# Tile 0's q, k, v, dt and z from rows without the norm's factor, weights in parts in the order of use, sixteen short passes ahead

## The chip, the core and the metric

The kernel runs on one NeuronCore of a Trainium2 chip. The metric is the device time of one execution in microseconds (us); the kernel before takes 754.74 us in the median of three runs (754.73 to 756.13). The core has five engines, each with its own queue of instructions that it works off in order: TensorE (PE, and PEld for its weight loads), VectorE (DVE), ScalarE (ACT), GpSimd (POOL) and SyncE (SP), which here issues most of the DMAs. Engines wait for each other by semaphores.

## The reference

One decoder layer: 1024 prompt tokens of 1024 channels and 8 sample tokens. Everything is float32.

```python
xn = rms_norm(x, w['norm1'])
proj = xn @ w['w_in']
q, k, v, z, xbc, dt_raw = jnp.split(proj, [Q_END, K_END, V_END, Z_END, XBC_END], axis=-1)
q = rope(rms_norm(q...), pos); k = rope(rms_norm(k...), pos)
attn = swa_banded(q, k, v, w['sinks'])
ssm  = ssd_mixer(z, xbc, dt_raw, ...)     # conv of width 4, SiLU, chunked scan, gate by silu(z)
h = x + concat(attn, ssm) @ w['w_out']
out = h + hier_moe(rms_norm(h, w['norm2']), ...)   # 32 experts, top 2 in the top group
```

The change touches only the first two lines, for the first 128 tokens. `rms_norm` multiplies each token's row by one number, `rsqrt(mean(x*x) + eps)`, and each channel by `norm1`. The token's number can be put on the row before the product with `w_in`, or on the product's row after it.

## The kernel before

Tokens are worked in eight tiles of 128, then the eight sample tokens, then the experts. Each engine has its own program; the order on each is the order of the code, written by hand. `now(eng, names, tile)` makes an engine wait until the named step of that tile is done, `last` until that of the tile before is.

Ahead of tile 0's body stands a start that only it has. SP queues the loads. Two copies of the tile's rows come: `x[0]` with tokens on partitions, from which ACT takes the sum of squares, and `x_chan[0]` (the buffer is called `mix_back` in the profile) with channels on partitions, which DVE multiplies by `norm1`. POOL makes `rstd`, the token's factor, from the sum of squares (L1550, L1552). PE spreads `rstd` over partitions (L1837), DVE multiplies `x_chan` by it into `xT[0]` (`tT` in the profile, L1067), and PE projects in this order: q (512 columns, L1740), k, v and dt (264 columns, L1740), xbc in two halves (L1780), the turned keys and queries (L1849 to L1856), and z (512 columns, L1740). A float32 matmul is two passes, and the profile lists each pass.

What the other engines do with it: ACT copies q, k, v, dt out of PSUM (L630 to L641), takes `a_neg = exp(a_log)` (L724) and the softplus of dt (L659, L661). DVE first negates `a_neg` (L1069, a wait on ACT), then works on dt and on the squares of q and k (L913 to L932); POOL makes their factors; DVE norms and rotates q and k (L939 to L959), does the conv of xbc's first half (L1083), copies the running sums and the turned q and k (`dve_keys`, L1091 to L1102), does the conv of the second half (L1083), and then begins tile 0's body: scores from PSUM (L1116), their maximum (L1124 to L1129), after ACT's exponentials the probabilities (L1132 to L1137), and the masked decay `m` (L1147), which PE waits for at L1900.

PE's tile body is: scores (L1874), q of the next tile (L1740), B against C and the turned xbc (L1881, L1883), k, v, dt of the next (L1740), a part of its xbc (L1780), the probabilities turned (L1895), the scan's products (L1900 to L1913), the rest of the next xbc, its keys, and its z.

Of the kernel before, what the change touches and what calls it, by code (L numbers as in the profile page):

```python
# [134 lines left out]
def layer_kernel(nc, I, O):  # L135
    with ExitStack() as ctx:
# [247 lines left out]
        def _(sp):  # L384
# [15 lines left out]
            sp.sem_inc(x_in[0], 16)  # L400
            sp.dma_start(x[0][:, :], flat_x[0:P, :]).then_inc(first_in, 16)
            sp.dma_start(par[:, :], I["parameters"]).then_inc(first_in, 16)
            sp.dma_start(con[:, 0:P], I["constants"][:, 0:P]).then_inc(first_in, 16)
            sp.dma_start(x_chan[0][:, :, :], I["x_prompt_by_channel"][0]).then_inc(x_in[0], 16)
            sp.dma_start(rope[0][:, :], I["rope"][0:P, :]).then_inc(x_in[0], 16)
            for half in range(2):
                kk = slice(half * KC // 2, (half + 1) * KC // 2)
                sp.dma_start(w_in[:, kk, 0:Q_END], w_rows[:, kk, 0:Q_END]).then_inc((w_q, late_in)[half], 16)
# [1811 lines left out]
```

## Time and profile before

| | |
|---|---|
| median of three runs | 754.74 us |
| the profiled execution | 755.83 us, of which the span of its instructions is 754.0 us |
| PE busy | 724.4 us, 96% of the span |
| DVE, ACT, POOL busy | 494.9, 272.3, 250.8 us |

Busy shares are over the whole span, and a PE that waits for little is not a PE whose start could not be earlier. The first tile's start is 46 us long (until PE begins the scores of tile 0), and the change lies wholly in it. There, the order in which the queues are worked off tells more than the shares: an engine's row carries its start, its length and, in brackets, how long the engine sat idle before it and what ended that.

### The profile page before, as it was taken

What the parts mean: (1) busy time and instruction counts of PE and PEld (TensorE: products, weight loads), DVE (VectorE), ACT (ScalarE), POOL (GpSimd) and SP (SyncE); (2) the same over time, 40 slices, a digit from 0 to 9 for tenths busy, and PEclk for the clock granted to TensorE, in tenths of its full rate; (3) what the DMA queues carried; (4) which work ended last, traced back from release to release, by engine and by line L of the source; (5) the groups of instructions that cost most, each with busy time, mean ns of one, the idle gap of its engine ahead of it and who ended that gap; (6) DMA issues with size and microseconds to landing.
All of it is one profiled execution on the core that took longest, in us unless ns stands there. A gap on an engine that the chain in (4) does not pass through costs nothing. (4 is left out here: it accounts for less than half of the span.)

```text
span 754.0 us, 13069 instructions
## 1 busy us (share of the span) xinstructions
PE 724.4 (96%) x4348; PEld 531.1 (70%) x4348; DVE 494.9 (66%) x1217; ACT 272.3 (36%) x655; POOL 250.8 (33%) x301
## 2 busy tenths in 40 slices
PE   4999999999999999999999999999699999999995
PEld 2958778685877868586546555555588888888884
DVE  2588979798896979889684557645545444444443
ACT  1345354544545454554443233221222222222221
POOL 1244133334413343431220013300345444444432
PEclk9999999999999999999999999999599999999998
DMA  9910301103030191103248778651269999999942
GB/s 307 380 50 1 115 1 59 56 1 114 0 113 0 58 262 53 59 0 96 82 148 283 241 282 289 235 223 57 86 208 337 330 333 324 340 335 332 344 94 41
DMA packets 58860, 125.66 MB, mean 167 GB/s; under 512 B 16188, under 2 KB 28508, under 8 KB 58668
## 3 DMA queue, kind: packets, MB, share of 16 engines
q1 hardware_dynamic: 47284, 99.94, 38.8%
q0 software_dynamic: 9216, 16.81, 9.7%
q10 hardware_dynamic: 2320, 8.42, 2.8%
q8 instruction: 20, 0.33, 0.2%
q14 instruction: 20, 0.16, 0.1%
HBM read 109.88 MB, written 33.12 MB: 190 GB/s over the span
## 5 line engine op out<-in xcount | busy, mean ns | idle before, releaser
L2133 PEld LDWEIGHTS bank<-w_arena 128*128 128x128 f32 x992 | 117.5, 195 | 15.6 <-issue 14.3
L2133 PE MATMUL bank<-w_arena 128*128 128x128 f32 x992 | 117.8, 278 | 0.9 <-ACT w_arena L870 0.9
L1798 PE MATMUL bank<-w_out_sb,mix_back 128*128 128x512 f32 x256 | 114.4, 596 | 0.0
L1798 PEld LDWEIGHTS bank<-w_out_sb,mix_back 128*128 128x128 f32 x256 | 47.0, 190 | 51.0 <-issue 50.9
L1740 PE MATMUL bank<-w_arena,tT 128*128 128x512 f32 (+1 forms) x192 | 73.5, 537 | 1.4 <-DVE tT L1067 1.4
L1740 PE MATMUL bank<-w_arena,xT 128*128 128x512 f32 (+1 forms) x192 | 71.6, 526 | 0.0
L1083 DVE SCALAR_TENSOR_TENSOR cv<-raw,par,cv 128x128 f32<-128x128 f32 x192 | 69.0, 420 | 2.4
L1485 DVE TENSOR_TENSOR w_arena<-w_arena,bank 128x128 f32<-128x128 f32 x32 | 9.2, 288 | 87.9 <-ACT w_arena L875 87.9
L1550 POOL TENSOR_TENSOR stat<-stat,eps 128x1 f32<-128x1 f32 (+4 forms) x35 | 9.6, 273 | 165.5 <-ACT junk L672 92.6
L2139 PE MATMUL bank<-w_arena 128*128 128x512 f32 x124 | 60.6, 611 | 0.7 <-DVE w_arena L1485 0.7
L1740 PEld LDWEIGHTS bank<-w_arena,tT 128*128 128x128 f32 x192 | 36.4, 194 | 33.0 <-issue 31.2
L1780 PEld LDWEIGHTS bank<-xT,w_arena 128*128 128x128 f32 x512 | 58.4, 192 | 0.5
L1780 PEld LDWEIGHTS bank<-tT,w_arena 128*128 128x128 f32 x512 | 58.2, 192 | 0.5 <-ACT qk L630 0.2
L1662 POOL DMA_INDIRECT out_y_prompt<-w_out_sb,idx_out x32 | 51.4, 1607 | 21.2 <-POOL idx_in L1649 12.4
L1780 PE MATMUL bank<-xT,w_arena 128*128 128x128 f32 x512 | 58.5, 275 | 0.0
L1780 PE MATMUL bank<-tT,w_arena 128*128 128x128 f32 x512 | 58.3, 275 | 0.0
L1740 PEld LDWEIGHTS bank<-w_arena,xT 128*128 128x128 f32 x192 | 35.5, 190 | 29.9 <-issue 28.1
L875 ACT ACTIVATE w_arena<-bank 128x128 f32<-128x128 f32 x32 | 8.9, 277 | 92.2 <-PE bank L2133 92.2
L1480 DVE TENSOR_TENSOR w_out_sb<-w_out_sb 32x1024 f32<-32x1024 f32 x32 | 39.1, 1222 | 1.1
L744 ACT ACTIVATE s<-s,top 128x256 f32<-128x256 f32 x64 | 31.6, 494 | 22.1 <-DVE top L1129 22.1
L1552 POOL TENSOR_TENSOR rstd<-stat,neg_half 128x1 f32<-128x1 f32 (+4 forms) x35 | 36.5, 1042 | 5.3 <-issue 0.5
L883 ACT ACTIVATE w_out_sb<-bank,gate_col 128x512 f32<-128x512 f32 x32 | 22.0, 687 | 42.1 <-PE bank L2139 33.8
(325 smaller groups left out, 1206.2 us busy)
## 6 DMA issues: line engine op xcount, KB each, us to landing
w_arena<-in_w_gate SPq DMA_DIRECT2D x31, 512.0 KB, 5.3
w_arena<-in_w_up SPq DMA_DIRECT2D x31, 512.0 KB, 6.2
w_arena<-in_w_down SPq DMA_DIRECT2D x31, 512.0 KB, 9.7
x<-in_x_prompt SPq DMA_DIRECT2D x16, 512.0 KB, 5.3
w_arena<-in_w_in SPq DMA_DIRECT2D x3, 2048.0 KB, 14.6
mix_back<-in_x_prompt_by_channel SPq DMA_DIRECT2D x8, 512.0 KB, 4.0
cum_rows<-cum_dram SPq DMA_DIRECT2D x8, 512.0 KB, 4.4
mix_dram<-mix SPq DMA_DIRECT2D x8, 512.0 KB, 5.1
```

The source lines that it names most:

```text
L744: act.activation(s[:, hh, :], s[:, hh, :], ACT.Exp, bias=top[:, 1, hh:hh + 1], accum_out=top[:, 2, hh:hh + 1])
L883: act.activation(yo[w][:, 0:512], bank[6][:, :], ACT.Copy, scale=gate_col[w][:, 0:1]).then_inc(E_["ya"], 1)
L1083: dve.scalar_tensor_tensor(out=cv[:, c, :], in0=raw[:, c, k:k + P], scalar=conv_w[:, c, k:k + 1], in1=cv[:, c, :], op0=ALU.mult, op1=ALU.add)
L1480: dve.tensor_tensor(decoded[DEC_AT:P, :], decoded[DEC_AT:P, :], yo[w][DEC_AT:P, :], ALU.add).then_inc(E_["dec"], 1)
L1550: pool.tensor_tensor(stat[0:n, col:col + count], stat[0:n, col:col + count], eps[0:n, 0:count], ALU.add)
L1552: pool.tensor_tensor(rstd[0:n, col:col + count], stat[0:n, col:col + count], neg_half[0:n, 0:count], ALU.pow).then_inc(S[done], 1)
L1662: pool.indirect_dma_start(y_prompt, bass.IndirectOffsetOnAxis(ap=idx_out[w][:, :].bitcast(U32), axis=0), out, None, bounds_check=SEQ - 1, ...
L1740: ins = pe.matmul(out, xT[u][:, k, 0:n], w_in[:, k, cols], start=k == 0, stop=k == KC - 1)
L1780: ins = pe.matmul(bank[half][:, c * P:(c + 1) * P], w_in[:, k, at:at + P], xT[u][:, k, :], start=k == 0, stop=k == KC - 1)
L1798: ins = pe.matmul(bank[out_bank(i, c)][:, :], mix_back[tile % 2][:, k, :], w_out[:, k, 512 * c:512 * c + 512], start=k == 0, stop=k == KC - 1)
L2133: ins = pe.matmul(out[:, a * P:(a + 1) * P], gu[:, a, k, :], xgT[w % 2][:, k, :], start=k == 0, stop=k == KC - 1)
L2139: ins = pe.matmul(bank[6 + c][:, :], hidT[w % 2], down[:, 512 * c:512 * c + 512], start=True, stop=True)
```

## The change

PE begins with eight matmuls (sixteen passes) of 128 columns on a buffer that POOL has set to zero. Then it projects q, then k, v and dt, then z, all from `x_chan` times `norm1` without the token's factor; DVE makes that product in four quarters, each with a semaphore count. ACT puts the factor on as the scale of its copies out of PSUM, and its SiLU of z now stands straight behind these copies, with z in PSUM bank 5. Only xbc is still projected from `xT`. In SP's queue `x[0]` and the identity (`con`) stand behind the weights of q, k, v, dt and z; q's weights come in three parts, z's in two, xbc's in four. The overflow experts' semaphores (`V`) are merged into others (`E_`); that part is left out of the diff.

```diff
+            sp.sem_inc(x_in[0], 32)
+            sp.dma_start(par[:, :], I["parameters"]).then_inc(lead_in, 16)
+            sp.dma_start(x_chan[0][:, :, :], I["x_prompt_by_channel"][0]).then_inc(lead_in, 16)
+            part_rows(slice(0, 2), 0, 0, Q_END, w_q)
+            part_rows(slice(2, 4), 0, 0, Q_END, w_q_next)
+            part_rows(slice(4, 8), 0, 0, Q_END, late_in)
             weights(Q_END, Q_END, V_END, w_kv)
             weights(W_DT, XBC_END, IN_DIM, w_kv)
+            part_rows(slice(0, 4), W_Z, V_END, Z_END, w_z)
+            part_rows(slice(4, 8), W_Z, V_END, Z_END, w_z_next)
+            sp.dma_start(x[0][:, :], flat_x[0:P, :]).then_inc(first_in, 16)
+            sp.dma_start(con[:, 0:P], I["constants"][:, 0:P]).then_inc(first_in, 16)
+            for half in range(2):
+                for at, landed in ((0, w_x), (256, w_x_next)):
+                    weights(W_XBC + 512 * half + at, Z_END + 512 * half + at, Z_END + 512 * half + at + 256, landed[half])
+            sp.dma_start(rope[0][:, :], I["rope"][0:P, :]).then_inc(x_in[0], 16)
...
-            act.activation(qk[0:n, 0:8, :].rearrange("p a b -> p (a b)"), bank[0][0:n, :], ACT.Copy).then_inc(S["qe"], 1)
+            act.activation(qk[0:n, 0:8, :].rearrange("p a b -> p (a b)"), bank[0][0:n, :], ACT.Copy, scale=scale).then_inc(S["qe"], 1)
...
-            act.wait_ge(first_in, 48)
+            act.wait_ge(first_in, 32)
             last(act, "xs", 0)
             act.activation(junk[:, :], x[0][:, :], ACT.Square, scale=D ** -0.5, accum_out=stat[:, 0:1]).then_inc(S["ssq"], 1)
-            act_q(act, 0, P)
-            act_kv(act, 0, P)
+            now(act, "xs", 0)
+            act_q(act, 0, P, rstd[:, 0:1])
+            act_kv(act, 0, P, rstd[:, 0:1])
+            now(act, "projz", 0)
+            act.activation(zs[:, :], bank[5][:, :], ACT.Silu, scale=rstd[:, 0:1]).then_inc(S["z"], 1)
+            act.wait_ge(lead_in, 32)
             act.activation(a_neg[:, :], a_neg[:, :], ACT.Exp).then_inc(T["aneg"], 1)
...
             act_raw(act, 0, P, 1)
-            act_z(act, 0, P)
             act_conv(act, 0)
...
-            dve.tensor_tensor(x_chan[0][:, :, :], x_chan[0][:, :, :], norm1[:, :].unsqueeze(2).to_broadcast([P, KC, P]), ALU.mult)
+            for quarter in range(4):
+                kk = slice(2 * quarter, 2 * quarter + 2)
+                dve.tensor_tensor(x_chan[0][:, kk, :], x_chan[0][:, kk, :], norm1[:, kk].unsqueeze(2).to_broadcast([P, 2, P]), ALU.mult).then_inc(head, 1)
...
+            pe.wait_ge(head, 1)
+            for k in range(8):
+                pe.matmul(bank[6][:, 0:P], rstd_row[:, :], rstd_row[:, :], start=True, stop=True)
...
+            quarters = tuple((2 * quarter, head, 2 + quarter) for quarter in range(4))
+            project(pe, 0, bank[0][:, :], P, slice(0, Q_END),
+                    (*quarters, (0, w_q, 16), (2, w_q_next, 16), (KC // 2, late_in, 16)), x_chan[0]).then_inc(S["projq"], 1)
+            project(pe, 0, bank[1][:, 0:W_Z - Q_END], P, slice(Q_END, W_Z), ((0, w_kv, 32),), x_chan[0]).then_inc(S["projk"], 1)
+            project(pe, 0, bank[5][:, :], P, slice(W_Z, W_XBC), ((0, w_z, 16), (KC // 2, w_z_next, 16)), x_chan[0]).then_inc(S["projz"], 1)
+            pe.wait_ge(first_in, 32)
             pe_rstd_row(0, bank[7][:, 2 * P:3 * P]).then_inc(S["xm"], 1)
-            pe_q(pe, 0, 0, P, ((0, w_q, 16), (KC // 2, late_in, 16)))
-            pe_kv(pe, 0, 0, P, ((0, w_kv, 32),))
+            now(pe, "xT", 0)
             for half in range(2):
                 pe.wait_ge(w_x[half], 16)
-                pe_xbc(pe, 0, 0, P, half)
+                pe_xbc(pe, 0, 0, P, half, (0, 1))
+                pe.wait_ge(w_x_next[half], 16)
+                pe_xbc(pe, 0, 0, P, half, (2, 3))
...
             pe_turn_keys(0)
-            pe_z(pe, 0, 0, P, ((0, w_z, 16),))
```

SP's queue at the program's start (names are target and source; `w_arena` holds the weights of `w_in`). Before:

```order
L401 DMA x<-in_x_prompt 128x1024
L402 DMA par<-in_parameters 128x222
L403 DMA con<-in_constants 128x128
L404 DMA mix_back<-in_x_prompt_by_channel 128x1024
L405 DMA rope<-in_rope 128x64
L408 DMA w_arena<-in_w_in 128x4x512 x2
L393 DMA w_arena<-in_w_in 128x8x256
L393 DMA w_arena<-in_w_in 128x8x8
L393 DMA w_arena<-in_w_in 128x8x512
L412 DMA con<-in_constants 128x821
```

And now:

```order
L403 DMA par<-in_parameters 128x222
L404 DMA mix_back<-in_x_prompt_by_channel 128x1024
L400 DMA w_arena<-in_w_in 128x2x512 x2
L400 DMA w_arena<-in_w_in 128x4x512
L392 DMA w_arena<-in_w_in 128x8x256
L392 DMA w_arena<-in_w_in 128x8x8
L400 DMA w_arena<-in_w_in 128x4x512 x2
L412 DMA x<-in_x_prompt 128x1024
L413 DMA con<-in_constants 128x128
L392 DMA w_arena<-in_w_in 128x8x256 x4
L417 DMA rope<-in_rope 128x64
L418 DMA con<-in_constants 128x821
```

`x`, which stood first, now stands behind the weights of q, k, v, dt and z.

ACT's queue from the sum of squares on, with the semaphores that a row waits for. Before:

```order
L721 ACTIVATE junk,stat<-x 128x1024 [waits first_in]
L630 ACTIVATE qk<-bank 128x512 [waits s_qkr,s_projq]
L639 ACTIVATE qk<-bank 128x128 [waits s_dta,s_vc,s_qkr,s_projk]
L640 ACTIVATE v_new<-bank 128x128
L641 ACTIVATE dt<-bank 128x8
L724 ACTIVATE par<-par 128x8
L659 ACTIVATE dt<-dt 128x8 [waits s_dtp]
L661 ACT_TABLE_LOAD
L661 ACTIVATE dt<-dt 128x8
```

And now (`par` is where `a_neg` lies, `zs` is the SiLU of z):

```order
L725 ACTIVATE junk,stat<-x 128x1024 [waits first_in]
L634 ACTIVATE qk<-bank,rstd 128x512 [waits s_qkr,s_projq,s_xs]
L643 ACTIVATE qk<-bank,rstd 128x128 [waits s_dta,s_vc,s_qkr,s_projk]
L644 ACTIVATE v_new<-bank,rstd 128x128
L645 ACTIVATE dt<-bank,rstd 128x8
L730 ACT_TABLE_LOAD
L730 ACTIVATE zs<-bank,rstd 128x512 [waits s_projz]
L732 ACT_TABLE_LOAD
L732 ACTIVATE par<-par 128x8 [waits lead_in]
L663 ACTIVATE dt<-dt 128x8 [waits s_dtp]
L665 ACT_TABLE_LOAD
L665 ACTIVATE dt<-dt 128x8
```

The copy of q waits for the token's factor (`s_xs`), and between the copies and `a_neg` now stand z's SiLU and two loads of function tables.

PE's queue before, up to the scores of tile 0 (`tT` is `xT[0]`, `mix_back` is `x_chan[0]`):

```order
L1837 MATMUL bank<-con,rstd 128x128
L1740 MATMUL bank<-w_arena,tT 128x512 x8
L1740 MATMUL bank<-w_arena,tT 128x264 x8
L1780 MATMUL bank<-tT,w_arena 128x128 x64
L1849 MATMUL bank<-dt,con 128x8
L1850 MATMUL bank<-dt,con 128x8
L1855 MATMUL bank<-con,qkr 128x128 x4
L1856 MATMUL bank<-con,qkr 128x128
L1837 MATMUL bank<-con,rstd 128x128
L1740 MATMUL bank<-w_arena,tT 128x512 x8
L1874 MATMUL bank<-kT,qT 128x256 x8
```

And now:

```order
L1844 MATMUL bank<-rstd_row 128x128 x8
L1750 MATMUL bank<-w_arena,mix_back 128x512 x8
L1750 MATMUL bank<-w_arena,mix_back 128x264 x8
L1750 MATMUL bank<-w_arena,mix_back 128x512 x8
L1849 MATMUL bank<-con,rstd 128x128
L1790 MATMUL bank<-tT,w_arena 128x128 x64
L1868 MATMUL bank<-dt,con 128x8
L1869 MATMUL bank<-dt,con 128x8
L1874 MATMUL bank<-con,qkr 128x128 x4
L1875 MATMUL bank<-con,qkr 128x128
L1849 MATMUL bank<-con,rstd 128x128
L1892 MATMUL bank<-kT,qT 128x256 x8
```

z has gone from behind the turned keys to ahead of xbc, and the matmul that spreads the factor from the first place to behind z.

## Rows read from the trace of the kernel before

**Rows 1.** The page: busy time and share of an engine, its instructions.

```profile
PE 724.4 (96%) x4348; PEld 531.1 (70%) x4348; DVE 494.9 (66%) x1217; ACT 272.3 (36%) x655; POOL 250.8 (33%) x301
```

**Rows 2.** Who PE waited for, 11.3 to 520 us: total, times, longest.

```profile
PE bank L1731 <- DVE x L970: 2.7, 5, 1.0
...
PE bank L1900 <- DVE cv L1147: 0.7, 1, 0.7
```

**Rows 3.** Timeline of PE, 22 to 70 us: start, length, engine, line, operation.

```profile
23.84 14.46 PE L1780 MATMUL bank<-tT,w_arena 128*128 128x128 f32 x128
...
39.30 7.03 PE L1740 MATMUL bank<-w_arena,tT 128*128 128x512 f32 x16
46.26 2.00 PE L1874 MATMUL bank<-kT,qT 64*128 64x256 f32 x16
...
63.39 1.91 PE L1895 MATMUL bank<-con,s 128*128 128x128 f32 x16
65.38 2.00 PE L1900 MATMUL bank<-xdt,cv 128*128 128x64 f32 x16
```

**Rows 4.** Timeline of DVE, 24 to 67 us; in brackets the idle time before.

```profile
24.68 0.17 DVE L1069 TENSOR_SCALAR par<-par 128x8 f32<-128x8 f32 x1 [13.56 <-ACT par L724]
...
29.70 0.82 DVE L939 TENSOR_TENSOR s<-qk,rstd 128x640 f32<-128x640 f32 x1 [1.63 <-POOL rstd L1552]
...
34.44 5.29 DVE L1083 SCALAR_TENSOR_TENSOR cv<-raw,par,cv 128x128 f32<-128x128 f32 x12
...
41.20 0.68 DVE L1102 COPY qT<-bank 128x512 f32<-128x512 f32 x1
...
47.61 2.48 DVE L1116 SCALAR_TENSOR_TENSOR s<-bank,mask 128x512 f32<-128x512 f32 x4
...
58.60 0.17 DVE L1132 TENSOR_TENSOR top<-top 128x8 f32<-128x8 f32 x1 [4.21 <-ACT top L745]
...
63.14 2.18 DVE L1147 TENSOR_TENSOR cv<-cv,cbm 128x512 f32<-128x512 f32 x2
```

**Rows 5.** Timeline of all engines, 5.5 to 11.3 us: from the rows to `xT`.

```profile
5.76 1.06 ACT L721 ACTIVATE junk<-x 128x1024 bf16<-128x1024 f32 x1 [2.11 <-DMA con<-in_constants]
...
7.32 1.62 POOL L1552 TENSOR_TENSOR rstd<-stat,neg_half 128x1 f32<-128x1 f32 x1
...
9.89 1.22 DVE L1067 TENSOR_TENSOR tT<-mix_back,bank 128x1024 f32<-128x1024 f32 x1 [1.38 <-PE bank L1837]
```

**Rows 6.** Timeline of ACT, 20 to 50 us.

```profile
20.48 0.60 ACT L630 ACTIVATE qk<-bank 128x512 f32<-128x512 f32 x1 [13.57 <-PE bank L1740]
24.04 0.28 ACT L639 ACTIVATE qk<-bank 128x128 f32<-128x128 f32 x1 [2.96 <-PE bank L1740]
...
24.42 0.22 ACT L724 ACTIVATE par<-par 128x8 f32<-128x8 f32 x1
...
25.88 1.28 ACT L661 ACT_TABLE_LOAD   x1
27.17 0.21 ACT L661 ACTIVATE dt<-dt 128x8 f32<-128x8 f32 x1
...
46.37 0.60 ACT L667 ACTIVATE zs<-bank 128x512 f32<-128x512 f32 x1 [4.41 <-PE bank L1740]
```

**Rows 7.** SP's issue of xbc's first half, and its DMA: KB, us to landing.

```profile
7.23 5.90 SPq L393 DMA_DIRECT2D w_arena<-in_w_in  x1
...
w_arena<-in_w_in SPq DMA_DIRECT2D x1, 2048.0 KB, 14.6
```

**Rows 8.** Stretches: length, PE busy (passes), granted clock, DMA share, GB/s.

```profile
0.00:20.80 20.80, 10.35 (x21) 1.00 0.94 316
12.00:14.00 2.00, 2.00 (x4) 1.00 1.09 378
20.00:24.00 4.00, 4.00 (x20) 1.00 1.04 394
...
531.00:533.00 2.00, 1.11 (x4) 0.50 0.03 8
```

More of the change, by code:

```diff
@@ L341, in layer_kernel @@
         kv_out = sem("kv_out")
+        lead_in, head, w_q_next, w_z_next = (sem(name) for name in ("lead_in", "head", "w_q_next", "w_z_next"))
+        w_x_next = [sem(f"w_x_next{half}") for half in range(2)]
         first_in, con_in, w_q, w_kv, w_z, late_in = (sem(name) for name in ("first_in", "con_in", "w_q", "w_kv", "w_z", "late_in"))
@@ L398, in token_rows, with part_rows @@
                 sp.dma_start(rope[u][:, :], I["rope"][rows, :]).then_inc(x_in[u], 16)
[L400 to L408, printed above, removed]
+            def part_rows(kk, at, start, stop, landed):
+                sp.dma_start(w_in[:, kk, at:at + stop - start], w_rows[:, kk, start:stop]).then_inc(landed, 16)
+            sp.sem_inc(x_in[0], 32)
[4 more added lines that the diff above has]
+            part_rows(slice(4, 8), 0, 0, Q_END, late_in)
             weights(Q_END, Q_END, V_END, w_kv)
             weights(W_DT, XBC_END, IN_DIM, w_kv)
-            weights(W_XBC, Z_END, Z_END + 512, w_x[0])
+            part_rows(slice(0, 4), W_Z, V_END, Z_END, w_z)
[6 more added lines that the diff above has]
+            sp.dma_start(rope[0][:, :], I["rope"][0:P, :]).then_inc(x_in[0], 16)
             sp.dma_start(con[:, P:C_END], I["constants"][:, P:C_END]).then_inc(con_in, 16)
-            weights(W_XBC + 512, Z_END + 512, XBC_END, w_x[1])
             token_rows(1, slice(P, 2 * P), slice(1, 2))
-            weights(W_Z, V_END, Z_END, w_z)
             def spill(tile, dst):
@@ L638, in act_kv @@
                 kvd = bank[7][0:n, 0:P], bank[7][32:32 + n, 0:P], bank[7][64:64 + n, 0:SH]
-            act.activation(qk[0:n, 8:10, :].rearrange("p a b -> p (a b)"), kvd[0], ACT.Copy)
-            act.activation(v_new[0:n, :], kvd[1], ACT.Copy)
-            act.activation(dt[0:n, 0, :], kvd[2], ACT.Copy).then_inc(S["qkv"], 1)
+            act.activation(qk[0:n, 8:10, :].rearrange("p a b -> p (a b)"), kvd[0], ACT.Copy, scale=scale)
+            act.activation(v_new[0:n, :], kvd[1], ACT.Copy, scale=scale)
+            act.activation(dt[0:n, 0, :], kvd[2], ACT.Copy, scale=scale).then_inc(S["qkv"], 1)
         def act_raw(act, tile, n, half):
@@ L899, in _ @@
                 with act.Fori(0, OVER_TILES) as j:
[L900 removed]
+                    act.wait_ge(E_["turn"], NE + j + 1)
                     act.activation(xgT[0][:, 0:4, 0:ROWS], bank[0][:, 0:4 * ROWS].rearrange("p (k f) -> p k f", k=4), ACT.Copy)
[L902 to L905 removed]
+                    act.activation(xgT[0][:, 4:8, 0:ROWS], bank[1][:, 0:4 * ROWS].rearrange("p (k f) -> p k f", k=4), ACT.Copy).then_inc(E_["xa"], 1)
+                    act.wait_ge(E_["up"], NE + j + 1)
+                    act.activation(sil[0], bank[4][:, 0:P], ACT.Silu).then_inc(E_["sil"], 1)
+                    act.wait_ge(E_["dn"], NE + j + 2)
                     act.activation(yo[0][:, 0:512], bank[6][:, :], ACT.Copy, scale=gate_col[0][:, 0:1])
[L907 removed]
+                    act.activation(yo[0][:, 512:D], bank[7][:, :], ACT.Copy, scale=gate_col[0][:, 0:1]).then_inc(E_["ya"], 1)
         def dve_front_dt(dve, tile, n):
@@ L1615, in _ @@
             pool_rows(1, False)
+            pool.wait_ge(lead_in, 32)
             pool_weigh(1, 1, 48)
-            pool.wait_ge(first_in, 48)
             pool_tile(0, 0, P, 96)
@@ L1732, in pe_turn_x, with project @@
             ins.then_inc(done, 1)
-        def project(pe, u, out, n, cols, landed=()):
+        def project(pe, u, out, n, cols, landed=(), rows=None):
+            rows = xT[u] if rows is None else rows
             for k in range(KC):
@@ L1739, in project @@
                         pe.wait_ge(one, count)
-                ins = pe.matmul(out, xT[u][:, k, 0:n], w_in[:, k, cols], start=k == 0, stop=k == KC - 1)
+                ins = pe.matmul(out, rows[:, k, 0:n], w_in[:, k, cols], start=k == 0, stop=k == KC - 1)
             return ins
```

45 lines of the change are left out of this document (17 added, 28 removed).

## Prediction

> **What bounds the kernel now.** I read the page first, then PE's waits, then the timelines of PE, DVE and ACT over the first 70 us. PE is busy for 96% of the span [rows 1], and from its first projection until 520 us its waits come to a few us, five on one DVE step and one on L1147 [rows 2]. So whatever delays PE once in that stretch is carried to the end, and whatever lets it start earlier is a gain, as long as what PE waits for is earlier too. That is the question here. In tile 0 there is a second chain as tight as PE. DVE starts at 24.68 us, released by ACT's `a_neg`, and runs to the end of L1147 at 63.14 + 2.18 = 65.32 us [rows 4]. On the way it waits only for its own round trips: 1.63 us for POOL's factors of q and k, 4.21 us for ACT's exponentials, which themselves wait for DVE's maximum. It begins the scores at 47.61, straight behind the second conv, although PE had begun them at 46.26. PE starts L1900, which needs L1147, at 65.38 [rows 3], 0.06 us after it is done; its own work ahead of it, L1895, is over at 63.39 + 1.91 = 65.30. PE and the DVE chain thus arrive at L1900 together: moving PE's start alone moves nothing there, and moving the DVE chain later moves PE.
>
> **The change part by part.**
>
> PE's start. Before, PE begins to project at 11.22 us, when `xT` is done (9.89 + 1.22 [rows 5]); its first passes run slowly, 4 starting in 2 us against 20 in 4 us later [rows 8]. Now it needs only `x_chan` times `norm1` and weights. The queue has carried 1135 KB with the first part of q's weights, 2671 KB with all of q's, 3727 KB with those of k, v and dt; worked forward at the mean 316 GB/s of the first 20.8 us, and back from 21.8 us at 394 [rows 8] as below, they land between 3.7 and 8.2, 8.7 and 12.2, 12.1 and 14.9 us. I take 6, 11 and 15, the last near its later end because of the many small rows of dt. So q ends near 15; k, v and dt take 3.6 us (264 columns where z's 512 take 7.03 [rows 3]) to 18.5, and z 7.0 to 25.5, its weights having landed by 20.2. The sixteen zero passes cost at most 16 x 0.5 us, the length of a slow pass of 512 columns [rows 8], so they are over by 10 us, before the last of q's weights has landed; that wait hides them, as it hides whatever clock they buy: I put both at nothing. Without the cover it would be 2 us either way, and z's end would still not be late for ACT (27.4 below).
>
> The rows `x[0]`. SP's DMAs land in the order of issue. Before, the first half of xbc's weights, issued at 7.23, landed 14.6 us later, at 21.8 [rows 7]. Up to and with it the queue had carried 512 + 111 + 64 + 512 + 32 + 2 x 1024 + 1024 + 32 + 2048 = 6383 KB. Now `x[0]` and the identity end at 111 + 512 + 2 x 512 + 1024 + 1024 + 32 + 2 x 1024 + 512 + 64 = 6351 KB, the same set without the 32 KB of `rope`. At 394 GB/s [rows 8] that is 0.1 us less: `first_in` at 21.7 us, against 5.7 before. Lower bound: in 20.8 us the DMA moved 316 GB/s x 20.8 us = 6.57 MB [rows 8], just over these 6.50 MB; so 20.8.
>
> From the rows to the factor: ACT's square began at 5.76 and POOL's `rstd` ended at 7.32 + 1.62 = 8.94 [rows 5], 3.2 us. So `rstd` at 24.9, or 24.0 at the lower bound.
>
> ACT then. Its copy of q now waits for `rstd`, although q lies in PSUM since 15: 25.0 to 25.6 (0.60). The three copies of k, v, dt take 0.5 (from 24.04 until just behind the start of `a_neg` at 24.42 [rows 6]): 26.1. Then a table load for SiLU, 1.28, to 27.4; SiLU of z, 0.60, to 28.0; a load for the exponential, 1.28, to 29.3; `a_neg`, 0.22, to 29.5. The added parts are the loads and SiLU, 3.2 us, on ACT's path to `a_neg` [rows 6]. Before, SiLU ran at 46.37, waiting for PE.
>
> DVE's chain. It waits for `a_neg` before anything of tile 0's dt, q and k. `a_neg` was done at 24.64 and is now done at 29.5, so the chain starts 4.8 us later: at 29.5. PE's spread of the factor (from 25.5, behind z) and DVE's `xT` (1.22, to 27.2) are done before that. Nothing of the chain is shorter than before, so each row of it moves by 4.8: the first conv from 34.44 to 39.2, the turned q from 41.20 to 46.0, the scores from 47.61 to 52.4, L1147's end from 65.32 to 70.1. What else it needs is early enough: xbc runs on PE from 27.2 to 41.6 (14.46 [rows 3]); its first half ends at 34.4, 4.8 us before DVE's conv wants ACT's copy of it, the second 5.1 us before its conv at 46.7. The keys, 1.0 us between xbc and z before (23.84 + 14.46 to 39.30), end at 42.6, ahead of DVE's copies of them. `rope` lands behind 6351 + 4096 KB, some 10.6 us after `first_in`, at 32.4, needed at 29.70 + 4.8 = 34.5; an error of 2 us there would begin to show.
>
> PE after that. It ends the keys at 42.6, and now has no z to fill the time until DVE has copied the turned q (41.88 + 4.8 = 46.7). The scores start at 46.7 instead of 46.26. From there to L1895 PE has 63.39 - 46.26 = 17.1 us of work, to 63.8, longer by what `xT` of tile 1 takes on POOL beyond the scores, which z used to hide. Then it has L1895, 1.9 us, and is held by DVE's probabilities and by L1147 until 70.1; so some 4 us of idle time hide any such delay. L1900 goes from 65.38 to 70.2.
>
> Sum: 4.8 us. All that PE does later follows in order, and since it waited for little else [rows 2], it is carried to the end; that DVE, ACT and POOL move along with PE from L1900 on keeps their distances. Against the profiled execution's own 755.83 us that is 760.6; the median of the three runs is 1.1 us lower, so 759.5.
>
> On the table loads: before, the load at 25.88 ended at 27.16 and its activation began at 27.17, so a switch costs its 1.28 us and no more [rows 6]. The Trainium skill's "ScalarE: Activation LUTs", in "What ACT_TABLE_LOAD costs", puts a switch at about 2.66 us, because a drain of about 1.38 us goes with the load; by this the two added loads would cost 2.8 us more. The trace disagrees, since no such gap stands in this row or ahead of it. The same page's "Table sets: the hidden batching unit" advises to batch functions by set; the new order goes against it, with SiLU between two others, and that the trace bears out as 1.28 us for each load.
>
> **Rivals.**
>
> Faster: PE is the only bound, and DVE's chain has slack that I overlook. PE's start then counts: keys at 42.6, the turned q copied between 0.7 us (its copy alone) and 2.6 us later (39.30 to 41.88 [rows 3, 4]), say 1.7, scores at 44.3 instead of 46.26: 752.7. For it speaks that PE is busy throughout; against it that PE arrives with L1147 and not before it. It decides only if `a_neg` is done by 24.64 - 2.0 = 22.6, so with `x[0]` landed by 14.8 (7.8 us from there to `a_neg`), which at 394 GB/s is 3.8 MB into the queue and not 6.5.
>
> No difference: `x[0]` at the lower bound (-0.9) and the table loads beside something else, so that they cost nothing (-2.6): 759.5 - 3.5 = 756.0. Against it, ACT's rows stand one behind the other.
>
> Slower still, by the clock: PE now idles about 4 us before the scores and twice for about 2 us before L1900. In the trace PE's granted clock fell to half (1.2 of 2.4 GHz) around 531 us, when PE was busy for 1.11 of 2 us [rows 8]. In the first gap the idle time behind it covers the loss; if the clock falls just before L1900, and the passes behind it run for some 4 us at the 4 in 2 us of the start instead of 20 in 4 us, some 2 us are lost: 761.5.
>
> Slower still, by a longer switch of tables: if another load's length again (1.28) went with each of the two, `a_neg` would be 2.6 later: 762.1. The Trainium skill's page on ScalarE, named above, speaks for it; the rows there speak against it.
>
> **How the numbers follow.** The forecast has 0.73, with 758.5 (`x[0]` at 20.8) to 760.6 (`rope` or xbc 1 us late) of its own; the clock 0.10; the longer switch 0.04; no difference 0.06; faster 0.07. A measurement of this kernel can tell about 0.2%, 1.5 us, from no change. Faster: 0.07. Within: 0.06. Slower: 0.73 + 0.10 + 0.04 = 0.87. The range leaves out the two better cases and the top: 757.0 to 762.0.
>
> **What would show it.** In the profile after: ACT's square at about 21.7, its copy of q right behind POOL's `rstd` at 25, not behind PE; two table loads between the copy of dt and `a_neg`; DVE's wait for `a_neg` ending at 29.5; PE idle for about 4 us ahead of the scores, ended by DVE, and again ahead of L1895 and L1900, ended by DVE's probabilities and masked decay; L1900's first pass near 70.2, and the distance from there to the span's end as before. If the square starts before 16, or L1900 begins before 65, the reasoning is wrong; if L1900 is at 70 and the end is not late by as much, what I called carried on was absorbed.

## The result and the profile after

The change makes the kernel slower: 761.90 us (median of 4 runs, 761.19 to 762.28) against 755.18 (4 runs, 754.73 to 756.13), a ratio of 1.0085 with a 95% interval of 1.007 to 1.01. The profiled span went from 754.0 to 760.4 us. The forecast was 759.5, with a range of 757.0 to 762.0: the median lies 0.1 us inside the range's upper end, and 2.4 us above the forecast.

In the code after, line numbers are shifted: `a_neg` is L732 on ACT, the DVE step that waits for it is L1077 (L1069 before), the masked decay L1155 (L1147), and the matmuls that need it L1918 (L1900). ACT's timeline from the rows on answers to [rows 5, 6]:

```profile
21.78 1.06 ACT L725 ACTIVATE junk<-x 128x1024 bf16<-128x1024 f32 x1 [18.12 <-DMA con<-in_constants]
...
23.95 0.69 ACT L634 ACTIVATE qk<-bank,rstd 128x512 f32<-128x512 f32 x1 [1.03 <-POOL rstd L1560]
...
25.33 1.28 ACT L730 ACT_TABLE_LOAD   x1
27.82 0.69 ACT L730 ACTIVATE zs<-bank,rstd 128x512 f32<-128x512 f32 x1 [1.21 <-PE bank L1750]
28.53 1.28 ACT L732 ACT_TABLE_LOAD   x1
29.82 0.21 ACT L732 ACTIVATE par<-par 128x8 f32<-128x8 f32 x1
```

ACT stands idle three times: 18.12 us for the rows and the identity, 1.03 for POOL's factor, and, in the SiLU's row, 1.21 for PE's z. The table was loaded by 26.61 and z was not there.

DVE's chain, beside [rows 4]:

```profile
30.06 0.17 DVE L1077 TENSOR_SCALAR par<-par 128x8 f32<-128x8 f32 x1 [0.80 <-ACT par L732]
...
39.83 5.20 DVE L1091 SCALAR_TENSOR_TENSOR cv<-raw,par,cv 128x128 f32<-128x128 f32 x12
...
46.50 0.68 DVE L1110 COPY qT<-bank 128x512 f32<-128x512 f32 x1
...
52.90 2.47 DVE L1124 SCALAR_TENSOR_TENSOR s<-bank,mask 128x512 f32<-128x512 f32 x4
...
68.44 2.18 DVE L1155 TENSOR_TENSOR cv<-cv,cbm 128x512 f32<-128x512 f32 x2
```

The five rows stand 5.38, 5.39, 5.30, 5.29 and 5.30 us behind theirs of before: the chain moved as one piece. PE's timeline, beside [rows 3]:

```profile
0.97 3.78 PE L1844 MATMUL bank<-rstd_row 128*128 128x128 f32 x16 [0.97 <-POOL rstd_row L1564]
7.54 20.24 PE L1750 MATMUL bank<-w_arena,mix_back 128*128 128x512 f32 x48 [2.79 <-DMA w_arena<-in_w_in]
...
29.32 14.56 PE L1790 MATMUL bank<-tT,w_arena 128*128 128x128 f32 x128 [1.31 <-DVE tT L1075]
...
47.28 3.59 PE L1892 MATMUL bank<-kT,qT 64*128 64x256 f32 x16 [2.23 <-issue]
...
70.67 2.00 PE L1918 MATMUL bank<-xdt,cv 128*128 128x64 f32 x16 [0.69 <-DVE cv L1155]
```

PE starts 3.7 us sooner than before and ends up 5.29 later at L1918, because it is held by DVE's row (0.69 in brackets). Its 48 passes of q, kv and z end at 27.78, not at 25.5. The reason is in the timeline of PE's weight loads, one for each pass, over q's first half:

```profile
7.51 0.50 PEld L1750 LDWEIGHTS bank<-w_arena,mix_back 128*128 128x128 f32 x2 [3.06 <-DVE mix_back L1072]
8.53 0.34 PEld L1750 LDWEIGHTS bank<-w_arena,mix_back 128*128 128x128 f32 x1 [0.52 <-issue]
...
12.80 0.30 PEld L1750 LDWEIGHTS bank<-w_arena,mix_back 128*128 128x128 f32 x1 [0.52 <-issue]
13.33 0.19 PEld L1750 LDWEIGHTS bank<-w_arena,mix_back 128*128 128x128 f32 x1 [0.24 <-issue]
```

Passes are 0.86 us apart up to 12.80, and 0.43 behind it. About six slow ones cost 2.6 us, after zero passes that had ended 2.79 us ahead of q. The number of slow passes is not fixed: e3 and e5 below have the same PE program up to here, and in their profiles about four were slow and the 48 passes took 19.23 us for the 20.24 here.

The distance of 5.3 us holds until the experts. PE's timeline there, of the kernel before, and below it of the one after:

```profile
534.87 1.13 PE L1822 MATMUL bank<-w_route,st_acc 128*8 128x36 f32 x16
...
541.17 1.84 PE L1731 MATMUL bank<-con,x 120*128 120x120 f32 x8 [3.08 <-DMA x<-t_dram,slot_tab]
543.88 5.76 PE L2133 MATMUL bank<-w_arena 128*128 128x128 f32 x32 [0.87 <-ACT w_arena L870]
549.47 0.53 PE L2122 MATMUL bank<-raw 128*128 128x32 f32 x4
```

```profile
540.15 1.13 PE L1832 MATMUL bank<-w_route,st_acc 128*8 128x36 f32 x16
...
546.83 1.84 PE L1740 MATMUL bank<-con,x 120*128 120x120 f32 x8 [3.76 <-DMA x<-t_dram,slot_tab]
549.54 6.76 PE L2150 MATMUL bank<-w_arena 128*128 128x128 f32 x32 [0.86 <-ACT w_arena L876]
556.13 0.53 PE L2140 MATMUL bank<-raw 128*128 128x32 f32 x4
```

From the routing matmuls to the first gathered rows it takes 6.68 us for 6.30, and the first expert's 32 passes 6.76 for 5.76, so the distance grows from 5.28 to 5.66 and to 6.66. The passes differ by when TensorE's clock came back from 1.2 to 2.4 GHz. Stretches of PE, first before, then after (length, busy, passes, granted clock, DMA share, GB/s):

```profile
546.00:548.00 2.00, 2.00 (x11) 0.51 0.24 92
548.00:550.00 2.00, 2.00 (x20) 1.00 0.00 0
```

```profile
554.00:556.00 2.00, 2.00 (x12) 0.57 0.00 0
556.00:558.00 2.00, 2.00 (x17) 1.00 0.00 0
```

Before, the granted clock is at 0.5 for some 4 us of the first expert, after for some 6, though PE is busy throughout in both. Nothing is added behind that: 5.3 + 0.4 + 1.0 = 6.7 us at the last expert's end, 6.4 at the span's.

### The profile page after: what moved, and what is told of

Read it like the earlier page. It is cut to its first block and busy times, and to the rows that moved or that the text cites. A ratio compares the mean times of both kernels' runs of the same rounds, so it can differ in the third digit from the quotient of the medians.

```text
span 760.4 us, 13109 instructions
## 1 busy us (share of the span) xinstructions
PE 730.9 (96%) x4364; PEld 536.6 (71%) x4364; DVE 494.8 (65%) x1220; ACT 275.4 (36%) x657; POOL 250.3 (33%) x302
## 5 line engine op out<-in xcount | busy, mean ns | idle before, releaser
L1790 PE MATMUL bank<-xT,w_arena 128*128 128x128 f32 x512 | 58.6, 275 | 1.8 <-ACT qk L634 1.8
L1790 PEld LDWEIGHTS bank<-xT,w_arena 128*128 128x128 f32 x512 | 58.3, 192 | 2.6 <-ACT qk L634 2.2
L1790 PE MATMUL bank<-tT,w_arena 128*128 128x128 f32 x512 | 58.5, 275 | 1.3 <-DVE tT L1075 1.3
L1790 PEld LDWEIGHTS bank<-tT,w_arena 128*128 128x128 f32 x512 | 58.1, 192 | 2.0 <-DVE tT L1075 1.5
L1750 PE MATMUL bank<-w_arena,tT 128*128 128x512 f32 (+1 forms) x144 | 53.7, 526 | 0.0
L1750 PEld LDWEIGHTS bank<-w_arena,tT 128*128 128x128 f32 x144 | 26.6, 190 | 22.4 <-issue 21.1
L1560 POOL TENSOR_TENSOR rstd<-stat,neg_half 128x1 f32<-128x1 f32 (+4 forms) x35 | 35.3, 1008 | 5.0
```

Of the source, the lines that this page charges most:

```text
L1560: pool.tensor_tensor(rstd[0:n, col:col + count], stat[0:n, col:col + count], neg_half[0:n, 0:count], ALU.pow).then_inc(S[done], 1)
L1750: ins = pe.matmul(out, rows[:, k, 0:n], w_in[:, k, cols], start=k == 0, stop=k == KC - 1)
L1790: ins = pe.matmul(bank[half][:, c * P:(c + 1) * P], w_in[:, k, at:at + P], xT[u][:, k, :], start=k == 0, stop=k == KC - 1)
```

## The experiments

Theory: the loss is ACT's path to `a_neg`, lengthened by late rows and by the SiLU of z with two table loads; DVE's chain hangs on it, and L1918 on that. Rivals: PE alone sets the pace; another cost of the new order does. Each ratio is to the kernel before, run beside it. The intervals of e2 to e6 all overlap that of the changed kernel (1.007 to 1.01), so their medians do not tell them apart from it; what they show is in the rows of one profile each.

**e1, the kernel before with a SiLU and its two loads ahead of `a_neg`.** The SiLU's output is not used.

```diff
             act_kv(act, 0, P)
+            act.activation(junk[:, 0:512], x[0][:, 0:512], ACT.Silu)
             act.activation(a_neg[:, :], a_neg[:, :], ACT.Exp)
```

> The kernel before with one thing added: on ACT, between the copies of k, v, dt and the exponential of a_neg, a SiLU of 128x512 of x[0] into a scratch buffer; its result is not used. It brings two table loads, 2 x 1.28 us, and about 0.6 us of its own. Theory (DVE's chain from a_neg to L1147 sets when PE goes on in tile 0): a_neg 3.1 us later, L1900 3.1 us later, total 3.1 us over the kernel before. Rival (PE alone is the bound, DVE has slack): PE's own start is untouched, total within 0.5 us of the kernel before. Rival of longer switches of tables: 5.7 us over.

Measured: 759.64 us, ratio 1.0051 (1.0034 to 1.0068). ACT, DVE, then PE:

```profile
24.51 1.28 ACT L724 ACT_TABLE_LOAD   x1
25.80 0.63 ACT L724 ACTIVATE junk<-x 128x512 bf16<-128x512 f32 x1
26.44 1.28 ACT L725 ACT_TABLE_LOAD   x1
27.73 0.21 ACT L725 ACTIVATE par<-par 128x8 f32<-128x8 f32 x1
```

```profile
27.98 0.17 DVE L1070 TENSOR_SCALAR par<-par 128x8 f32<-128x8 f32 x1 [18.46 <-ACT par L725]
```

```profile
68.64 2.00 PE L1901 MATMUL bank<-xdt,cv 128*128 128x64 f32 x16 [0.69 <-DVE cv L1148]
```

The chain starts 3.30 us later than in [rows 4] and the matmuls behind it 3.26 later than in [rows 3], with PE's own start untouched. PE alone sets no pace here, and a load costs its 1.28 us and not twice that. The Trainium skill ("ScalarE: Activation LUTs", "What ACT_TABLE_LOAD costs") has a drain of about 1.38 us go with each load; an estimate by that page is 5.9 us for these two with the SiLU. The trace disagrees: the rows stand one behind the other without such a gap, and the chain moved by 3.30.

**e2, the changed kernel with the rows early.**

```diff
             part_rows(slice(2, 4), 0, 0, Q_END, w_q_next)
+            sp.dma_start(x[0]...); sp.dma_start(con[:, 0:P]...)
             part_rows(slice(4, 8), 0, 0, Q_END, late_in)
...
-            sp.dma_start(x[0]...); sp.dma_start(con[:, 0:P]...)   # from behind z
```

> The changed kernel with x[0] and the identity queued behind the second part of q's weights instead of behind z's; nothing else. Theory (a_neg is held by z's end on PE, through the SiLU in front of it, since the changed kernel's ACT waited 1.2 us for PE there): rstd some 10 us earlier, z's end and a_neg unchanged, total within 0.4 us of the changed kernel, 6 to 7 us over the kernel before. Rival (the rows x[0] hold the chain, as the prediction had it): a_neg earlier by several us and the total at least 2 us under the changed kernel.

Measured: 762.02 us, ratio 1.0081 (1.0065 to 1.0098). The square begins at 10.44 instead of 21.78, and ACT then waits in another place:

```profile
21.29 1.28 ACT L730 ACT_TABLE_LOAD   x1
27.35 0.69 ACT L730 ACTIVATE zs<-bank,rstd 128x512 f32<-128x512 f32 x1 [4.78 <-PE bank L1750]
```

`a_neg` comes 0.47 us sooner and no more. The rows are not what holds it alone; z is as late (it ends at 27.32). The theory holds.

**e3, `a_neg` first and the SiLU of z behind the softplus.**

```diff
+            act.activation(a_neg[:, :], a_neg[:, :], ACT.Exp)   # ahead of the square
             act.wait_ge(first_in, 32)
...
-            act.activation(zs..., ACT.Silu, scale=rstd)
-            act.activation(a_neg[:, :], a_neg[:, :], ACT.Exp)
             act_softplus(act, 0, P)
+            act.activation(zs..., ACT.Silu, scale=rstd)
```

> The changed kernel with ACT's order changed alone: a_neg ahead of the sum of squares, the SiLU of z behind the softplus. Theory: ACT's copies are done at 25.3 us, but DVE, in order, still waits for the spread factor behind z on PE and makes xT until 29.3; its chain then starts at 29.3 instead of 30.06: 0.8 us under the changed kernel. Rival (SiLU and its two loads cost what they take, as the prediction's sum had them): 3.2 us under. Rival (PE alone is the bound): no difference.

Measured: 760.83 us, ratio 1.0063 (1.0046 to 1.008). DVE's chain starts 1.58 us sooner, at 28.48, now behind `xT` and so behind z on PE. The theory had 0.8; the other 0.7 is that z, with fewer slow passes in this profile, ended at 27.09 for 27.78. L1918 moves by 0.53 only, to 70.14. DVE shows what took over:

```profile
34.46 0.83 DVE L945 TENSOR_TENSOR s<-qk,rstd 128x640 f32<-128x640 f32 x1 [2.59 <-DMA rope<-in_rope]
```

The rope table is queued behind all of xbc's weights, and lands here, at about 34.4 us; the prediction had it at 32.4.

**e4, forty passes on zeros instead of sixteen.**

```diff
-            for k in range(8):
+            for k in range(20):
                 pe.matmul(bank[6][:, 0:P], rstd_row[:, :], rstd_row[:, :], start=True, stop=True)
```

> The changed kernel with 20 matmuls on zeros (40 passes) instead of 8, so that PE is busy until about 7.4 us, when q's first weights land. Theory: the clock stays at its upper level through q, the six slow passes go, z ends 2.6 us earlier, and ACT, which then no longer waits for z, makes a_neg 1.2 us earlier: 1.2 us under the changed kernel. Rival (PE alone is the bound): 2.6 us under. Rival (the rows hold the chain): no difference. If passes on zeros don't raise the clock, the slow passes stay and nothing changes, or the longer lead costs up to 1 us.

Measured: 761.54 us, ratio 1.0077 (1.006 to 1.0094).

```profile
0.97 7.57 PE L1844 MATMUL bank<-rstd_row 128*128 128x128 f32 x40 [0.97 <-POOL rstd_row L1564]
9.00 17.53 PE L1750 MATMUL bank<-w_arena,mix_back 128*128 128x512 f32 x48 [0.46 <-issue]
```

With zeros up to q, the 48 passes take 17.53 us for 20.24, and no slow one is left. z ends at 26.5, the SiLU waits for nothing, and now the rows hold `a_neg`. The forecast of 1.2 us did not come: in this run the rows landed 0.8 later, for a reason that the trace does not show, `a_neg` came 0.4 sooner, and L1918 gains 0.17. Rows and z are two waits within some 1.2 us of each other; removing one shows the other.

**e5, e3 with the rope table queued behind the identity.**

```diff
             sp.dma_start(con[:, 0:P]...).then_inc(first_in, 16)
+            sp.dma_start(rope[0][:, :], I["rope"][0:P, :]).then_inc(x_in[0], 16)
...
-            sp.dma_start(rope[0]...)   # from behind xbc's weights
```

> The changed kernel with a_neg first and the SiLU of z behind tile 0's softplus (as e3), and with tile 0's rope table queued right behind the rows and the identity instead of behind xbc's weights. Theory (in e3 the rope table took over: VectorE's L945 stood 2.59 us for it and began at 34.46, while POOL's statistics were done at 33.5): with the table early L945 starts about 1 us sooner, at 33.5, and the matmuls of line 1918 begin at about 69.2, where e3 had 70.14 and the changed kernel 70.67; median about 760. Rival (the first convolution's wait for xbc's first half would have held it anyway, since xbc starts at 28.6 behind z in both): L1918 stays at 70.1 and the median within 0.3 us of e3's.

Measured: 760.58 us, ratio 1.0066 (1.0053 to 1.008). L945 begins at 33.18 on DVE, right behind POOL's factors, and L1918 on PE at 69.10, for the 69.2 expected:

```profile
33.18 0.83 DVE L945 TENSOR_TENSOR s<-qk,rstd 128x640 f32<-128x640 f32 x1 [1.64 <-POOL rstd L1560]
```

```profile
69.10 2.00 PE L1918 MATMUL bank<-xdt,cv 128*128 128x64 f32 x16 [0.69 <-DVE cv L1155]
```

The third wait in the row, the rope table, is thereby shown (0.3 us of the gain is z, which ended at 26.77 here). What is left of the loss stands on z, which PE does ahead of `xT` and xbc; that is argued here, and tried in e7.

**e6, the changed kernel without zero passes.**

```diff
-            for k in range(8):
-                pe.matmul(bank[6][:, 0:P], rstd_row[:, :], rstd_row[:, :], start=True, stop=True)
```

> The changed kernel without the sixteen passes on zeros. Theory (the 2.8 us gap between the zeros and q loses what they warmed: six passes of q at 0.86 us follow it in the changed kernel): the number of slow passes is six or a few more, z ends within 1 us of 27.8, line 1918's first matmul within 0.7 us of 70.67, and the median within 0.7 us of the changed kernel's. Rival (the zeros bring part of the warming; without them q starts with as many slow passes as the zeros and q had together, some sixteen to twenty at 0.86 instead of 0.43): z ends 3 to 5 us later, the SiLU and a_neg with it, and the median is 3 to 5 us over the changed kernel's.

Measured: 761.29 us, ratio 1.007 (1.0057 to 1.0083), as with them.

```profile
7.37 19.57 PE L1750 MATMUL bank<-w_arena,mix_back 128*128 128x512 f32 x48 [7.37 <-DMA w_arena<-in_w_in]
```

The 48 passes take 19.57 us without zeros, and 19.23 to 20.24 with them in three profiles (e3, e5, the changed kernel); z ends 0.8 us sooner than in the changed kernel and L1918's counterpart starts at 70.05 for 70.67, which is no more than such profiles differ by. Sixteen passes that stop 2.8 us before q buy nothing that can be seen.

**e7, a new order.** Rows and rope early, `a_neg` first, `xT` ahead of xbc right behind kv, and z back where it was.

```diff
 # SP: par, x_chan, w_q, w_q_next, x[0], con, rope, late_in (rest of q), kv, xbc, con, tile 1, z
 # ACT
+            act.activation(a_neg..., ACT.Exp)      # ahead of the square
-            act.activation(zs..., ACT.Silu, scale=rstd)
             act_raw(act, 0, P, 1)
+            act_z(act, 0, P)
 # PE
-            project(pe, 0, bank[5]..., slice(W_Z, W_XBC), ...)
             pe_turn_keys(0)
+            pe_z(pe, 0, 0, P, ((0, w_z, 16),))
```

> The changed kernel in another order: x[0], the identity and the rope table queued behind the first half of q's weights; a_neg's exponential ahead of the Square; the spread of the factor and xT ahead of xbc as soon as kv is through; z's weights last in the queue, and z on TensorE and ScalarE back where the kernel before has them (behind the turned keys, and behind the second half of xbc's copies). Theory (the loss came from the order: the rows' wait and z with its SiLU stood ahead of a_neg and of xbc; projecting without the factor by itself gains, since q starts at 7.5 instead of 11.2): kv ends at 21, xbc starts at 21 to 22 (23.84 before), line 1918's matmuls (1900 before) begin 2 to 3.5 us ahead of the kernel before's 65.38, median 751.5 to 754. Rival (the transfers set the pace of the lead as before: the xbc weights land no sooner, or in parts of 1 KB rows that move slower): xbc's passes start or pause at the kernel before's times, L1918 within 0.5 us of 65.38 and median 755 to 756.

Measured: 755.44 us (12 runs) beside 755.53, ratio 0.9994 (0.9984 to 1.0005).

```profile
7.57 13.72 PE L1748 MATMUL bank<-w_arena,mix_back 128*128 128x512 f32 x32 [2.82 <-DMA w_arena<-in_w_in]
...
22.82 14.56 PE L1788 MATMUL bank<-tT,w_arena 128*128 128x128 f32 x128 [1.31 <-DVE tT L1073]
...
64.23 1.90 PE L1916 MATMUL bank<-xdt,cv 128*128 128x64 f32 x16
```

The whole loss is gone by order alone, with the projection without the factor still in. xbc starts 1.0 us ahead of [rows 3] and L1916 1.15; the forecast gain of 2 us or more at that line did not come, and the median is the rival's. What was ahead is gone behind the first expert, whose passes took 6.75 us in this profile for 5.76 before.

**e8, e7 with 32 zero passes** (`range(16)` in the loop of e4).

> e7 with 32 passes on zeros ahead of q instead of 16, so that they end shortly before q's weights are there. Theory (the gap between zeros and q lost the warming, e4 kept it with 40): q's passes are at 0.43 us from the first or second one, kv ends 2 to 2.5 us sooner than in e7, and the line-1918 matmuls and the median go 1 to 2 us under e7's, if xbc's weights have landed by then. Rival (the weights' transfers bound the lead): kv ends sooner but xbc waits for its weights, and the median is within 0.5 us of e7's.

Measured: 756.85 us, ratio 1.0013 (1.0004 to 1.0022).

```profile
7.87 3.67 PE L1748 MATMUL bank<-w_arena,mix_back 128*128 128x512 f32 x8 [0.32 <-DMA w_arena<-in_w_in]
13.50 8.93 PE L1748 MATMUL bank<-w_arena,mix_back 128*128 128x512 f32 x24 [1.95 <-DMA w_arena<-in_w_in]
```

q's first half runs at full pace, then PE stands 1.95 us for the second, and passes are slow again (granted clock 0.70 over 12 to 16). xbc starts at 23.96, 1.1 behind e7. Wrong in the forecast: kv does not end sooner, but at 22.4 for 21.3. The rival is right that transfers bound the lead, but it is q's second half that PE waits for and not xbc, and it costs 1.4 us over e7 where the rival said 0.5.

**e9, e8 with rows, identity and rope queued behind the second half of q's weights.**

> e8 with x[0], the identity and the rope table queued behind the second half of q's weights instead of ahead of it. Theory (in e7 and e8 the transfers set kv's end, in turn with the clock: e8's q stood 1.95 us for its second half, at 13.5, and the stop cost the warmth again, so that kv ended at 22.3): q's 16 passes run without a stop from 7.9 to 14.8 at 0.43 us, kv ends at 18.5 to 19.5, xT at about 20.5 and xbc starts at 20 to 21 (22.8 in e7, 24.0 in e8, 23.84 in the kernel before); line 1918's matmuls begin at 61.5 to 63, and the median is 1.5 to 3 us under the kernel before's (752.5 to 754). Rival (kv's or xbc's weights, or z's at the end of the queue, are late whatever the order: what is queued ahead of them is the same in bytes): xbc starts no earlier than 22, or z stands for its weights behind the turned keys, L1918 within 0.7 us of e7's 64.1, and the median as e7's.

Measured: 755.52 us beside 755.00, ratio 1.0002 (0.9993 to 1.0011).

```profile
16.83 3.83 PE L1748 MATMUL bank<-w_arena,mix_back 128*128 128x264 f32 x16 [1.43 <-DMA w_arena<-in_w_in]
...
22.19 14.56 PE L1788 MATMUL bank<-tT,w_arena 128*128 128x128 f32 x128 [1.31 <-DVE tT L1073]
...
38.56 7.11 PE L1748 MATMUL bank<-w_arena,tT 128*128 128x512 f32 x16 [0.64 <-DMA w_arena<-in_w_in]
```

Now kv waits for its weights, and z at the queue's end for its own. The forecast of 752.5 to 754 fails; the rival of late weights holds.

**e10, e9 with xbc's weights in two transfers of 2 KB rows.**

```diff
-                for at, landed in ((0, w_x), (256, w_x_next)):
-                    weights(W_XBC + 512 * half + at, ..., landed[half])
+                weights(W_XBC + 512 * half, Z_END + 512 * half, Z_END + 512 * half + 512, w_x[half])
```

> e9 with xbc's weights in two transfers of 2 KB rows instead of four of 1 KB rows. Theory (1 KB rows moved at some 357 GB/s against 394 for 2 KB rows, but a whole half must land before its first pass): xbc starts 0.5 to 1.5 us later than in e9, since its first half has 2.1 MB to land behind kv, and L1918 and the median move by as much, up. Rival (the faster rows give it back, or xbc starts behind xT anyway): xbc starts within 0.3 us of e9's, z's weights are there about 1 us sooner, and the median is the same or up to 0.7 us lower.

Measured: 754.63 us beside 755.00, ratio 0.9994 (0.9985 to 1.0003). xbc starts at 22.06 (e9: 22.19) and z no longer waits, since the DMA moved 392 GB/s over 20 to 24 us for e9's 358: the rival of faster rows. The matmuls of L1900 begin at 63.45, 1.93 ahead of [rows 3], but the span is 0.4 us shorter only. Of the rest 0.4 went in the tiles that follow, 0.6 from the routing to the first gathered rows, and 0.5 in the first expert's passes.

**e11, e10 with kv's weights ahead of the rows.**

> e10 with x[0], the identity and the rope table queued behind kv's weights instead of ahead of them. Theory (in e10 kv stands 1.41 us for its weights, behind 0.6 MB of rows, identity and rope; at e10's 370 GB/s these are some 1.6 us): kv starts at 15.3 and ends at about 19, the rows land at about 16.5 and their factor is there at 19, so xT and xbc start some 1.3 us sooner (20.7 for 22.06), line 1913's matmuls begin at 62.1 to 63 where e10 had 63.4 (z's weights at the queue's end may take up to 0.8 of it), median 0.5 to 1.3 us under e10's. Rival (the rows are then what is late: x[0], Square, POOL's root and the copies of q, k and v on ScalarE): ScalarE's copies end no earlier than e10's 21.3, xbc starts within 0.4 us of 22.06, and the median is e10's or above.

Measured: 756.23 us beside 755.49, ratio 1.0012 (1.0001 to 1.0024). PE, and its stretches:

```profile
21.69 16.16 PE L1787 MATMUL bank<-tT,w_arena 128*128 128x128 f32 x128 [2.79 <-DMA w_arena<-in_w_in]
```

```profile
20.00:24.00 4.00, 2.31 (x16) 0.86 1.05 393
24.00:28.00 4.00, 4.00 (x28) 0.71 1.05 397
28.00:32.00 4.00, 4.00 (x39) 1.00 1.03 389
```

kv ends at 18.4 and `xT` is done at 20.15, as forecast. What comes then is neither the theory's nor the rival's cause, though xbc's start and the median come out as the rival had them (ACT's copies end at 19.7, not 21.3): xbc's first half is not there until 21.7, PE stands 2.79 us, its granted clock falls from 1.00 to 0.71, and xbc takes 16.16 us for 14.56. In this profile being early cost 1.6 us.

**e12, e11 without zeros.**

> e11 without its 32 passes on zeros. Theory (zeros that end just before q keep the clock up: e9's q has no slow pass; without them the first five or six cost 0.43 us more each): q ends 2 to 2.6 us later, at 17.5, kv 19 to 21, and since in e11 kv's end and the rows' factor stand close together, xbc starts 1 to 2 us later and the median is 0.7 to 2 us above e11's. Rival (q's and kv's weights set the pace and the slow passes fit into the waits for them): kv ends within 0.5 us of e11's and so does the median.

Measured: 754.71 us beside 755.49, ratio 0.9992 (0.9983 to 1.0).

```profile
7.34 13.50 PE L1747 MATMUL bank<-w_arena,mix_back 128*128 128x512 f32 x32 [7.34 <-DMA w_arena<-in_w_in]
...
22.38 14.56 PE L1787 MATMUL bank<-tT,w_arena 128*128 128x128 f32 x128 [1.31 <-DVE tT L1072]
```

The opposite of the forecast: with slow passes PE arrives when xbc's weights are there, has no stop, and the median is 1.5 us below e11's. It is the lowest ratio of all, with 1.0 as the end of its interval, and not told apart from e7's and e10's 0.9994. By e11 xbc's weights allow no start before 21.7 us; e7, e9, e10 and e12 start within 1.1 us of that (22.06 to 22.82), the kernel before at 23.84. With this amount of data ahead of xbc there are at most some 2 us to be had at xbc's start, and the end kept less of them than a measurement of this kernel can tell.

## Why the prediction was right, step by step

- *Where the number fell.* The direction and the path were right, and 759.5 was 2.4 us low. The forecast's own bounds were 758.5 to 760.6; 761.90 lies above them, in the part of the range that stood for the rivals of the clock (761.5) and of the longer switch (762.1), neither of which is what happened at L1918. That the range still holds it, by 0.1 us, is luck. Of the 2.4, some 0.4 is a median of the kernel before that came out higher (755.18 for 754.74), and 1.6 stands in the profiled span, by a mis-sized term and a cost at the experts, both below.
- *The bound.* PE and DVE's chain arrive at L1900 together, and the later moves both: shown by e1, where 3.30 us on `a_neg` became 3.26 at the matmuls. The rivals "faster" and "longer switch" fall by e1 too. In tile 0 of the kernel before, L1900's weight loads stood 0.31 us for DVE; the 0.7 us of [rows 2] is a later tile's (at 197.88 us).
- *The rows.* `first_in` at 21.7: the square began at 21.78. From there to `rstd` 3.2 us were taken over from before; it took 2.14, since POOL's power took 0.58 us (L1560, from 23.34) for the 1.62 of [rows 5]. This put ACT's copies 0.8 us ahead of the forecast.
- *z on PE: the term that was mis-sized.* It was to end at 25.5, before ACT wants it at 27.4; it ended at 27.78 and added a wait of 1.21 us. q started at 7.54 instead of 6 (+1.5). About six passes ran at half pace (+2.6); the step that put the clock at nothing had a wait for the rest of q's weights hide them, some 2 us, and that wait did not come (-2). Its 0.5 us for a slow pass was also too low: the four passes that [rows 8] counts in 2 us include ones that only reach into the stretch, and the weight loads of these passes stand 0.86 us apart in the kernel before too. The sentence that without this cover "z's end would still not be late for ACT" fails, as q started late too and the table was loaded by 26.61 already. e4 takes the slow passes away and the wait with them. With the z of e3 or e5 (27.09, 26.77) the wait would have been 0.5 or 0.2 us: its size was this profile's.
- *ACT to `a_neg`.* The two loads took 1.28 us each, as read from before; the SiLU 0.69 for 0.60. Earlier copies (-0.8), the wait for z (+1.2) and the longer SiLU (+0.1) make the chain's start 30.06 for 29.5, +5.38 for +4.8.
- *The chain.* Each row moved by the same amount, as said; L1155 ended at 70.62, and L1918 followed at 70.67 for the forecast 70.2. The rope table, said to begin to show if 2 us late, was 2 us late and indeed the next wait (e3, e5): it was counted at 394 GB/s, and the weights ahead of it, now in 1 KB rows, moved at 358 (24 to 28 us).
- *PE behind it.* It stood 2.23 us ahead of the scores, not 4, since xbc came 2.1 later than forecast behind the late z. The second stop came ahead of L1790 and not of L1913: 1.79 us, for ACT's copy of the next tile's q. The scores' 16 passes took 3.59 us for 2.00 there, at a clock granted at 0.50 over 48 to 50 us, and the idle time behind them covered it, as the clock rival's first half had it. Its second half did not come: L1918's passes took 2.00 as before.
- *Carried to the end.* Right for 5.3 us up to the experts. There 1.4 us came that no step had. Some 0.4 recurs in all twelve kernels with the changed code (6.5 to 6.9 us from routing to gathered rows, 6.30 before, 6.35 in e1), so it goes with that code. It lies in the first gather, which took 4.8 us from issue to landing before, 4.9 in e1 and 5.3 to 5.7 in those twelve. Its cause is open: the merged semaphores of the overflow experts are one candidate, and no run tried them alone. The other 1.0 is the first expert's passes, 5.3 to 6.8 us in single profiles of these kernels, 5.76 before and 6.03 in e1. Why the clock comes back sooner or later there stays open.

So the sum was +4.8 where the span had +6.4: +0.5 at L1918, by z, +0.4 and +1.0 at the experts, less 0.3 at the end of the span. The cause of the first 5.3 us is shown by e1, e5 and e7; that of the 1.4 at the experts is not.

## What to carry to other kernels

Where two engines arrive at one instruction together, anything put ahead of the second one's first input is paid almost in full (e1: 3.26 of 3.30 us); that an earlier start of the first alone gains nothing is argued here and was not run by itself: look for who starts the second chain before moving work onto its engine. When a wait is removed, list the next ones with their times; here rows, z and the rope table stood within 2 us of each other, and each edit alone showed the next. In a lead that waits for weights, passes that run sooner only meet the queue, and in e8 and e11 a stop of 2 to 3 us was followed by slow passes that cost more than the time won. Costs of about 1 us are not read from one profile: z's end, the rows' landing and the first expert's passes each differed by 0.8 us or more between profiles of nearly the same program.

## What the runs showed of the hardware

- Passes on operands that are all zero bring those behind them to full pace: with 40 such passes up to 0.46 us ahead of q none of q's was slow (e4, 17.53 us for 48 passes), with 16 that ended 2.8 to 3.1 us ahead four to six were (changed kernel, e3, e5), and without any about five (e6). The column of the granted clock reads 1.00 in e4 and in the changed kernel alike, so the spacing of the passes is what shows it at the kernel's start; later stops show in the column too (0.70 in e8, 0.71 in e11).
- A stop of PE ahead of tile 0's scores was followed by a granted clock of 0.50 (1.2 GHz) in e5 (1.69 us), the changed kernel (2.23) and e4 (3.34), and by 1.00 (2.4 GHz) in e2, e3 and e6 (2.33, 2.39, 2.46): the length of the stop alone does not tell.
- POOL's power of 128 x 1 took 1.62 us in the profile before and 0.57 in e1, whose instructions are the same up to there; 0.58 in the changed kernel.
- Transfers of xbc's weights in 1 KB rows moved 358 GB/s, in 2 KB rows 392, over the same 20 to 24 us of e9 and e10.
